# Router logits and turned tokens taken from X times g, per-token norm factor applied later, with written-out expert rounds and a two-bank tail

**Profile.** One profiled execution on the slowest core, in us unless ns is written; L12 is line 12 of the kernel. 1 busy time (PEld: TensorE's weight loads), 2 busy tenths in 40 slices (PEclk: granted clock), 3 DMA queues, 4 the chain that ended last, 5 costly groups with the idle time before them and its releaser, 6 DMA issues.

```text
span 1755.8 us, 22566 instructions
## 1 busy us (share of the span) xinstructions
PE 1636.2 (93%) x8490; PEld 1369.6 (78%) x8491; DVE 1281.9 (73%) x1213; ACT 945.6 (54%) x835; POOL 96.9 (6%) x119
## 2 busy tenths in 40 slices
PE   5979878999988987999999999999999999999996
PEld 2469778999978776788888788888788888888884
DVE  7966345566354436688888788888798888888884
ACT  2022034443344423677676677676577776776773
POOL 2660010200010000000000000000000000000000
PEclk8986589999988567999999999999999999999999
DMA  1000065955555002599898799998899998999990
GB/s 64 20 6 1 7 239 163 255 203 175 174 163 198 1 1 97 216 365 364 340 362 318 300 359 368 338 363 312 307 359 362 345 357 318 340 363 356 348 362 32
DMA packets 61647, 422.24 MB, mean 240 GB/s; under 512 B 8142, under 2 KB 8294, under 8 KB 11505
## 3 DMA queue, kind: packets, MB, share of 16 engines
q1 hardware_dynamic: 58496, 411.03, 61.8%
q0 software_dynamic: 3056, 9.85, 2.9%
HBM read 413.97 MB, written 6.88 MB: 240 GB/s over the span
## 4 chain that ended last, share of the span: by engine, by line
PE 90%; DVE 6%; ACT 2%; issue 1%; DMA 1%; SPq 0%; DVEq 0%; ACTq 0%
PE ps L1419 24%; PE ps L1420 24%; PE ps L1421 24%; PE ps L1326 3%; PE ps L1308 1%; PE ps L1627 1%; PE ps L1616 1%; DVE WL L998 1%; PE ps L1397 1%; PE ps L1398 1%; PE ps L1411 1%; PE ps L1372 1%; PE ps L1507 1%; PE ps L1347 1%; ACT WH L518 1%
## 5 line engine op out<-in xcount | busy, mean ns | idle before, releaser
L998 DVE TENSOR_TENSOR WL<-raw,WH 128x2048 fp32r<-128x2048 f32 x387 | 885.8, 2292 | 221.9 <-ACT WH L518 216.8
L518 ACT CAST WH<-raw 128x2048 fp32r<-128x2048 f32 x387 | 739.1, 1911 | 198.1 <-PE ps L1421 194.4
L1419 PE MATMUL ps<-WH,XEH 128*128 128x512 f32 x896 | 360.0, 402 | 9.8 <-issue 6.2
L1420 PE MATMUL ps<-WL,XEH 128*128 128x512 f32 x896 | 355.7, 397 | 0.0
L1421 PE MATMUL ps<-WH,XEL 128*128 128x512 f32 x896 | 355.5, 397 | 0.0
L1419 PEld LDWEIGHTS ps<-WH,XEH 128*128 128x128 f32 x896 | 169.3, 189 | 48.8 <-issue 10.4
L1421 PEld LDWEIGHTS ps<-WH,XEL 128*128 128x128 f32 x896 | 169.4, 189 | 41.3
L1420 PEld LDWEIGHTS ps<-WL,XEH 128*128 128x128 f32 x896 | 169.4, 189 | 38.6
L1419 PE MATMUL ps<-WH,AFH 128*128 128x512 f32 x448 | 179.3, 400 | 2.0 <-DVE WL L998 2.0
L1421 PE MATMUL ps<-WH,AFL 128*128 128x512 f32 x448 | 177.6, 396 | 0.0
L1420 PE MATMUL ps<-WL,AFH 128*128 128x512 f32 x448 | 177.5, 396 | 0.0
(11 more groups left out here) (363 smaller groups left out, 1995.7 us busy)
## 6 DMA issues: line engine op xcount, KB each, us to landing
raw<-in_we SPq DMA_DIRECT2D x336, 1024.0 KB, 5.0
raw<-in_wd SPq DMA_DIRECT2D x51, 1024.0 KB, 5.0
bias_rows<-SC POOLq DMA_DIRECT2D x1, 3072.0 KB, 36.1
BIAS<-bias_rows POOLq DMA_DIRECT2D x16, 128.0 KB, 9.6
X<-in_xT SPq DMA_DIRECT2D x1, 1056.0 KB, 5.2
out_yT<-XN SPq DMA_DIRECT2D x2, 528.0 KB, 2.7
out_ks<-KCT POOLq DMA_DIRECT2D x1, 1024.0 KB, 5.0
out_vs<-VC POOLq DMA_DIRECT2D x1, 1024.0 KB, 9.8
```

What stands on the lines that cost most here:

```text
L518: a.copy(WH[tile[2] % SPLIT][:, :], raw[slot_][:, :]).then_inc(sem("hi_made"), 1)
L998: v.tensor_tensor(WL[tile[2] % SPLIT][:, :], raw[tile[2] % RING][:, :], hi_, ALU.subtract)\
L1419: t_.matmul(out, sh, mh, start=first, stop=False)
L1420: t_.matmul(out, sh, ml, start=False, stop=False)
```

**Timings so far.**

| | us |
|---|---|
| median of 3 runs | 1764.06 (1761.0 to 1765.47) |
| the profiled execution, its own time | 1757.56 |
| its span, first to last instruction | 1755.8 |
| PE busy | 1636.2 (93%) |
| DVE busy | 1281.9 (73%) |
| ACT busy | 945.6 (54%) |
| mean granted TensorE clock, share of full | 0.928 |

**Computes.**

```python
def rmsnorm(x, g):
    y = x * lax.rsqrt(jnp.mean(x * x, axis=-1, keepdims=True) + EPS)
    return y * g

x = x + o @ w_o[j]                       # output projection
h = rmsnorm(x, g_ffn[l])
logits = h @ w_router                    # 8 logits for each token
top_v, top_i = lax.top_k(logits, 2)
gates = softmax(top_v)
for e in range(8):                       # every expert; comb is the gate, or 0
    out = out + comb[..., e:e + 1] * swiglu(h, w_gu[e], w_down[e])
x = x + out
return rmsnorm(x, g_final)
```

**Patch.** Seven things are changed together.
- In the output projection DVE makes XN = X times g of each finished chunk at once. PE makes for each chunk the sum of squares (32 equal rows of bank 4) and the 8 logits (rows 32 to 39 of bank 4, router weights stationary, 264 tokens moving), and turns the chunk's 256 prompt tokens. These logits and tokens lack the norm factor.
- After the projection ACT copies the 40 rows out (ST), PE turns them into token order, DVE copies them (LGS), ACT takes the root of a 128 x 3 array, DVE its reciprocal (rtok). Top-2 works on the unscaled logits; the gap before the Exp is multiplied by rtok; ACT's and DVE's split of the turned tokens multiplies by rtok.
- The order of the halves is HT_ORDER, DSP is made by three wider instructions, the first gather runs in two halves of four chunks into banks 4 to 7, its split too, and the first product needs only the first half; XE2 and the gates come behind it. `hi` and `lo` of tile 53 move behind the routing.
- ACT's table load for Exp is issued ahead of the split of the tokens.
- The loop over experts is written out for all eight, with constants in place of registers (`number`).
- For the last expert YEH, YEL, scatter and addition go by halves, the first half in banks 0 to 3, the second in 4 to 7, and neither waits for the other's addition.
- The last norm starts with the first half of X, squares into XN with no buffer wait, without drain and `moe_done`; the output is stored in four parts.

```diff
-HT_BANK = (1, 2, 5, 6, 7, 0)
+HT_BANK = (5, 7, 6, 2, 0, 1)
+HT_ORDER = ((0, 0), (1, 0), (2, 0), (0, 1), (1, 1), (2, 1))
...
+        def number(eng, value):
+            return value if isinstance(value, int) else eng.snap(value)
...
@@ SP @@
-            for k in range(2):
-                sp.wait_ge(sem("xn_ready"), 4 * KC + 4 * (k + 1))
-                sp.dma_start(yT[:, 4 * k:4 * k + 4, :], XN[:, 4 * k:4 * k + 4, :]).then_inc(sem("y_stored"), 16)
+            for k in range(4):
+                sp.wait_ge(sem("xn_ready"), 3 * KC + 2 * (k + 1))
+                sp.dma_start(yT[:, 2 * k:2 * k + 2, :], XN[:, 2 * k:2 * k + 2, :]).then_inc(sem("y_stored"), 16)
...
@@ ACT @@
-                if n == NDENSE - 1:
-                    norm_root(3)
-                hi(dense(n + SPLIT))
+                if n < NDENSE - 1:
+                    hi(dense(n + SPLIT))
+            act.wait_ge(sem("logits_made"), 1)
+            act.wait_ge(sem("st_cleared"), 1)
+            a.copy(ST[:, 0:NT], ps[0:LO + E, 4, 0:NT]).then_inc(sem("routing_kept"), 1)
+            act.wait_ge(sem("routing_ready"), 1)
+            a.activation(root3[:, :], LGS[:, :, 0], ACT.Sqrt, bias=epsb[:, :], scale=1.0 / D)\
+                .then_inc(sem("root_ready"), 1)
+            table_ahead(ACT.Exp)
             act.wait_ge(sem("kv_stored"), 64)
+            act.wait_ge(sem("rstd_ready"), 4)
+            for n, (t, hf) in enumerate(HT_ORDER):
...
+                a.activation(dst, ps[0:rows, HT_BANK[2 * t + hf], :], ACT.Copy, scale=rtok[0:rows, t:t + 1])\
+                    .then_inc(sem("hth_ready"), 1)
+            act.wait_ge(sem("gap_ready"), 1)
+            a.activation(r4[:, :, :], r3[:, :, :], ACT.Exp).then_inc(sem("gexp_ready"), 1)
+            hi(dense(NDENSE - 1 + SPLIT))
...
+            act.wait_ge(sem("gathered"), 1)
+            a.copy(XEH[:, 0:4, :], gathered(0, 4, 2)).then_inc(sem("first_xeh"), 1)
+            act.wait_ge(sem("gathered"), 2)
+            a.copy(XEH[:, 4:8, :], gathered(0, 6, 2)).then_inc(sem("xeh_ready"), 1)
+            act.wait_ge(sem("xel_ready"), 1)
+            a.copy(XE2[:, :, :], gathered(1, 4)).then_inc(sem("second_kept"), 1)
+            expert_gate_up(0, 0)
+            for e in range(E):
+                expert_rest(e, kind_of_next(e), e // 2)
...
-            norm(4, sem("moe_done"), lambda c: 1)
+            for c in range(KC):
+                if c % 4 == 0:
+                    act.wait_ge(sem("x_added"), number(act, any_more * 2 + c // 4))
+                a.activation(XN[:, c, :], X[:, c, :], ACT.Square).then_inc(sem("squared"), 1)
+            norm_root(4)
@@ DVE @@
+            for n in range(O0, NDENSE):
...
+                for c in (c0, c0 + 1):
+                    dve.wait_ge(sem("resid_o"), c + 1)
+                    v.tensor_scalar(XN[:, c, :], X[:, c, :], vec[:, G_FFN1, c:c + 1], None, ALU.mult)\
+                        .then_inc(sem("xg_ready"), 1)
+                if n < NDENSE - 1:
+                    lo(dense(n + SPLIT))
...
+            dve.wait_ge(sem("routing_turned"), 1)
+            v.tensor_copy(LGS[:, :, :], ps[:, 3, 0:3 * (LO + E)].rearrange("p (t e) -> p t e", t=3))\
+                .then_inc(sem("routing_ready"), 1)
...
+            dve.wait_ge(sem("rstd_ready"), 4)
+            ht_lo(0)
+            ht_lo(1)
             dve.wait_ge(sem("pos_made"), 1)
...
+            v.tensor_tensor(DSP[:, 0:2, :].rearrange("p t (e n) -> p t e n", e=2),
+                            slots.to_broadcast([P, 2, 2, P]), wide_pos(P, slice(0, 2), [P, 2, 2, P]), ALU.is_equal)\
+                .then_inc(sem("dispatched"), 4)
+            for base in (0, LO):
+                v.tensor_tensor(DSP[base:base + TS, 2, :]...
+            for n in range(2, 6):
+                ht_lo(n)
...
+                v.tensor_tensor(XEL[:, c4, :], gathered(0, 4 + 2 * i, 2), XEH[:, c4, :].bitcast(F32), ALU.subtract)\
+                    .then_inc(sem("first_xel") if i == 0 else sem("xel_ready"), 1)
+            lo(dense(NDENSE - 1 + SPLIT))
+            dve.wait_ge(sem("gexp_ready"), 1)
...
-            dve.drain()
-            v.memset(cnt[:, 0:1], 0.0).then_inc(sem("moe_done"), 1)
@@ PE @@
+            def sum_and_logits(c):
+                pe.wait_ge(sem("squared"), KC * 3 + c + 1)
+                t_.matmul(ps[0:LO, 4, 0:NT], ones[:, 0:LO], SQ[:, c % 2, :], start=(c == 0), stop=(c == KC - 1))\
+                    .then_inc(sem("sq_summed"), 1)
...
+                pe.wait_ge(sem("xg_ready"), c + 1)
+                mm = t_.matmul(ps[LO:LO + E, 4, 0:NT], WR[:, c, :], XN[:, c, :], start=(c == 0), stop=(c == KC - 1))
...
                 if n > O0:
                     for c in range(2 * (n - O0) - 2, 2 * (n - O0)):
-                        norm_part(3, c)
+                        sum_and_logits(c)
+                        turn_tokens(c)
...
+            def scatter_last(r):
+                pe.wait_ge(sem("gs_split"), number(pe, r + 1))
+                for i in range(2):
+                    pe.wait_ge(sem("ye_split"), number(pe, 2 * r + (i + 1)))
+                    scatter_half(i, 4 * i)
...
-            with pe.Fori(0, E // 2 - 1) as e2:
-                expert_rest(pe.snap(e2 * 2), "second")
-                expert_rest(pe.snap(e2 * 2 + 1), "pair", e2)
-            expert_rest(pe.snap(zero + (E - 2)), "second")
-            expert_rest(pe.snap(zero + (E - 1)))
+            pe.wait_ge(sem("dispatched"), 8)
+            for i in range(2):
+                pe.wait_ge(sem("ht_ready"), 3 * i + 3)
+                for c in range(4 * i, 4 * i + 4):
+                    mm = gather_chunk(ps[:, 4 + c // 2, (c % 2) * 2 * P:(c % 2 + 1) * 2 * P], c)
+                mm.then_inc(sem("gathered"), 1)
+            expert_gate_up(0, 0)
+            for e in range(E):
+                expert_rest(e, kind_of_next(e), e // 2)
```

More of the change, by code:

```diff
@@ L258, in tokens, with kind_of_next, gathered @@
             return P if t < 2 else TS
-        def gathered(half):
-            return ps[:, 0:4, :].rearrange("p b (c n) -> p (b c) n", c=2)[:, :, half * P:half * P + P]
+        def kind_of_next(e):
+            return None if e == E - 1 else "pair" if e % 2 else "second"
+        def gathered(half, bank=0, banks=4):
+            return ps[:, bank:bank + banks, :].rearrange("p b (c n) -> p (b c) n", c=2)[:, :, half * P:half * P + P]
         loaded = [sem(f"tile_loaded_{i}") for i in range(RING)]
@@ L1165, in _ @@
+            link(v.scalar_tensor_tensor(out=POS[:, :, :], in0=before, scalar=1.0, in1=SELM[:, :, :],
                                         op0=ALU.add, op1=ALU.mult))
             link(v.tensor_scalar(POS[:, :, :], POS[:, :, :], -1.0, None, ALU.add))
[L1168 to L1171 removed]
@@ L1571, in _ @@
                     for c in range(2 * (n - O0) - 2, 2 * (n - O0)):
-                        norm_part(3, c)
+                        sum_and_logits(c)
+                        turn_tokens(c)
             for c in range(KC - 2, KC):
-                norm_part(3, c)
-            pe.wait_ge(sem("root_ready"), 4)
-            pe.wait_ge(sem("router_loaded"), 16)
-            for k in range(KC):
-                pe.wait_ge(sem("xn_ready"), 3 * KC + k + 1)
-                for t in range(3):
-                    rows = tokens(t)
-                    mm = t_.matmul(ps[0:rows, 3, t * E:(t + 1) * E], XN[:, k, t * P:t * P + rows], WR[:, k, :],
-                                   start=(k == 0 and t == 0), stop=(k == KC - 1), skip_group_check=True)
@@ L1585, in _ @@
             for t in range(3):
                 rows = tokens(t)
-                for hf in range(2):
-                    for k in range(4):
-                        mm = t_.transpose(ps[0:rows, HT_BANK[2 * t + hf], k * P:(k + 1) * P],
-                                          XN[:, 4 * hf + k, t * P:t * P + rows], ident[:, :])
-                    mm.then_inc(sem("h_turned"), 1)
-            pe.wait_ge(sem("sel_ready"), 1)
-            for t in range(3):
-                rows = tokens(t)
-                out = ps[0:rows, 4, t * E:(t + 1) * E]
-                for u in range(t):
-                    t_.matmul(out, ones[:, 0:rows], SELM[:, u, :], start=(u == 0), stop=False)
-                t_.matmul(out, tri[0:rows, 0:rows], SELM[0:rows, t, :], start=(t == 0), stop=True)
@@ L1600, in _ @@
-            for t in range(3):
-                rows = tokens(t)
-                mm = t_.matmul(ps[0:1, 4, 3 * E:4 * E], ones[0:rows, 0:1], SELM[0:rows, t, :],
+                mm = t_.matmul(ps[0:1, 3, pos0 + 3 * E:pos0 + 4 * E], ones[0:rows, 0:1], SELM[0:rows, t, :],
                                start=(t == 0), stop=(t == 2))
             mm.then_inc(sem("pos_made"), 1)
-            pe.wait_ge(sem("hth_ready"), 6)
             def gather(n_spread, experts=2):
@@ L1710, in _ @@
                         r = pe.value_load(plan[0:1, bass.ds(i + 2 * E, 1)], min_val=E, max_val=E + 4)
-                        gather(pe.snap(r * 4 + 4), 1)
+                        gather(number(pe, r * 4 + 4), 1)
```

(5 more changed lines are left out.)

307 lines of the change are left out of this document (170 added, 137 removed).

**Effect.** Run time went down by 2.2%.

The changed kernel takes 1722.70 us (median, 1720.61 to 1726.32) where the kernel before takes 1761.96 (1758.63 to 1765.47): the ratio is 0.9779, 95% interval [0.9762, 0.9796], 39.3 us less. The forecast was 1733.7, 30.4 less, in a range from 1723 to 1746; the time lies at its lower edge, 0.3 us outside. The two profiled executions, which the rows describe, differ by 36.1 us (1757.56 and 1721.48) and their spans by 36.5 (1755.8 and 1719.3).

The account below looks back on a forecast made before the run. The prediction took PE to bound the kernel (93% of the span busy) and gained where it was not fed or ran at half clock: 15.3 routing + 9.5 rounds + 5.6 tail = 30.4, so 1764.06 became 1733.7 us, range 1723 to 1746.

Parts of the forecast that it names:

- The case that was given 0.58: Whole kernel: the main forecast of 1733.7 us holds, within its own range of 1730 to 1738 us.
- the second rival: Projection and routing: the array overlaps a chunk's sum and logits, 3.6 us less on PE, 1730.1 us; chance 0.12.
- Output projection: Added logits and transposes for chunks 0 to 3 and form switches end the projection later: 2.7 + 0.65 us.
- a change of form: Output projection on PE: each switch of the array's form between differing output rows costs 0.08 us, between 0 and 0.2.
- Chunks 4 to 7: After the projection, PE's sums, logits and transposes for these chunks plus switches take 5.1 us, to 680.3.
- Selection to gather: Routing: from 680.3 the selection stands at 683.5, and the gather can start at 687.9.
- Gather and first product: Gather takes 7.0 us, first product starts at 694.9 without its slow start (1.6 gained), 0.5 lost at tile 54.
- Routing in sum: Projection's end through first product: 14.2 + 1.6 - 0.5 = 15.3 us gained, between 10 and 19.
- Rounds: Experts written out: two loop turns, each 3.1 us idle and 1.6 slow pace, go; 9.5 us gained, lower bound 6.2.
- the third rival: Experts: loop turns cost nothing net because something else holds the round after them, 1743.2 us; chance 0.08.
- the fourth: Experts: straight code starves PE's instruction fetch, each stop costing 4.7 us, 1818 us in all; chance 0.03.
- Tail: Last product's end to span's end: halved scatter, earlier norm and quarter stores end it 5.6 us earlier (3.5 to 8).

Follow-up runs that it names:

- e4: Changed kernel with the old norm, logits and routing put back, new rounds and tail kept: 1747.13 us, ratio 0.9905.
- e1: Changed kernel with the loop over pairs of experts put back on PE, ACT and DVE: 1733.46 us, ratio 0.9836.
- e5: Changed kernel with a transpose put between the norm sum and the logits of every chunk: 1729.88 us, single execution.
- e6: Changed kernel with 12 and 13 constant matmuls added on PE while it waits for the selection and selection matrix: 1725.19 us, ratio 0.9787.
- e9: e10 plus 7 and 11 constant matmuls in PE's routing waits, ACT's tile 53 cast behind XEH, and DVE's gates and plan later: 1718.50 us, ratio 0.9758.
- e3: Kernel before with only the expert loop written out for all eight on PE, ACT and DVE: 1750.86 us, ratio 0.9932.
- e1b: Changed kernel with the loop over pairs of experts put back on PE alone: 1731.67 us, single execution.
- e2: Changed kernel with the whole old tail put back (scatter, squares through the two-chunk buffer, two stores): 1730.59 us, ratio 0.9822.
- e10: e7 with the branch turned round, so the last norm stands in the straight path on PE, ACT and DVE: 1720.52 us, ratio 0.9767.
- e7: Changed kernel reading the number of rounds into registers before expert 7's last waits, beside the last product: 1721.97 us, ratio 0.9773.

**Why the prediction was right, and where it was wrong.**

The direction, the bound (PE) and all three places were right; the forecast's sum of 30.4 stands against 36.1 in the profiled executions. The case that was given 0.58, 1730 to 1738 us, did not come, and the second rival alone, 1730.1, does not reach the measured time either. Step by step:

- **Output projection**, forecast +3.35: measured +2.5 between the two profiles, +2.0 where the clock came up alike (e4 28.0, e1 30.0). The step that failed is "adds, for each chunk, a logits matmul ... so 0.445": the logits cost nothing, as they run beside the sum. Against it stands the size of a change of form, 0.08 in the forecast, 0.13 in e5. A chunk cost 0.93 - 0.445 = 0.485 more than before, four of them 1.9.
- **Chunks 4 to 7**, forecast 5.1: 3.5 (673.17 to 676.70). The same step; the second rival's mechanism holds, and its 3.6 us are about what e5 shows when the added changes of form are taken off. It had a chance of 0.12 where the forecast had 0.58; the rows of before could not tell, as they show no such pair.
- **Selection to gather**, forecast 3.2 and 4.4: 2.9 and 4.4. Exp's table ahead of the split is nearly free: 1.28 us of load and no drain behind it (677.73, 679.02, 679.13), as the forecast took from the earlier trace rows, and DVE then waits 0.32 for the first turned tokens (679.91).
- **Gather and first product**, forecast 7.0, no slow start, 0.5 lost at tile 54: 7.2 (6.1 in other executions), none, and 0.2. At full clock the gather takes 4.9 (e6, e9), where the prediction's 40 x 0.12 is 4.8 and not 4.7.
- **Routing in sum**, forecast 15.3: 18.2 between the profiles, 21.0 in the pair of e4 and the changed kernel. Its upper bound of 19 did not foresee that the old routing itself varies by 2.6 with the clock.
- **Rounds**, forecast 9.5: 10.0 (e1), 9.4 (e3), 10.6 (e1b). Right in size and in reason, idle time and slow pace behind it; the third rival (no gain) and the fourth (starved fetch) are out.
- **Tail**, forecast 5.6: 7.8. Two terms were mis-sized: the branch on PE, priced at 3.1 like a turn of the loop, is 2.36 with its reading, and the sums, "I take 5.0", took 3.83, full clock throughout. That is 1.9 of the 2.2. The second is partly luck: e4 and e6 have the same tail code and took 5.63 and 5.51 for these sums, so that the new tail lies between 18.8 and 21.0 us and the old one (before, e2, e3) between 26.8 and 27.6.
- **From profile to median.** The forecast took its 30.4 from the median. Of the measured 39.3 the profiles show 36.1, of which 1.15 come from ahead of the projection. The rest, 3.2, lies in where the profiled executions stand among the others: before's was 4.4 under its median, the changed one's 1.2.

So the error of 11.0 us (1733.7 to 1722.7) is made of 2.8 for the routing and the experts, 2.2 for the tail, 1.15 ahead of the projection, 3.2 less 0.4 (what lies around the spans) for the base, and 2.1 because the median of before came down from 1764.06 to 1761.96 with more runs.

**What to carry to other kernels.**

A loop whose turn stops the bounding engine costs the stop and the slow pace behind it, which one look at that engine's waits and at the record durations behind the stop priced well here (9.5 forecast, 9.4 to 10.6 measured). A factor that commutes with a linear step can be applied after it, and a positive factor of a token does not change which of its logits are largest; here that took a whole norm off the path, and the small matmuls that it moved under other work were cheaper still, as the two that fill different columns of the array ran at the same time. After such a change the next limits are small and named by the timeline (here a jump, a cast that stands ahead in a queue, a gather at half clock), and each was worth a microsecond or two only where all that waits beside it moved too: e6 alone gained nothing, e9 3 us, 1.1 of them by the tail that it shares with e10.

**What the runs showed of the hardware that was not expected.**

- Two fp32 matmuls of 32 and 8 output columns, into different rows of one bank, begin within 0.02 us of each other (673.17 and 673.17, 675.48 and 675.50); a chunk takes 0.93 us with them adjacent and 1.62 with a transpose between them.
- PE's loop over two experts stops 3.1 to 4.0 us at each turn, while its dense loop shows no stop at all. Two views of the kernel before: the stretch of one turn of the first (us: length, then busy time and records of PE and its weight loads), and all that PE waited for from 255 to 430, which holds the second; both waits end by 303.96, where it starts.

```profile
979.47:1236.50 257.03, 255.37 (x1158) 207.27 (x1158) 220.06 (x136) 179.44 (x119) 0.00 (x0) 0.99 0.89 342
```

```profile
PE ps L1419 <- DVE XNL L782: 4.9, 1, 4.9
PE ps L1308 <- ACT SQ L440: 1.1, 1, 1.1
```

A turn of the dense loop is 6 tiles of 48 matmuls, 288, a quarter of 1158. The Trainium skill, "Runtime: NRT & Kernel Launch", section "Instruction fetch mechanics", gives 2048 instructions as the size of PE's instruction memory and states that a taken branch whose target is not in the current 2-page window waits for a fetch. If the window is the whole of the 2048, the two loops agree with it: a turn of the first holds 1158 matmuls and as many weight loads, one of the second 288 and as many. If it is two of the page's blocks of 256 instructions, the second loop would wait too, and it does not. No kernel with another length of body was tried, so this stays an explanation, not a finding.
- Behind the last product, reading one number into PE's registers cost 1.04 us (e7 against the changed kernel), and jumping over an arm that is not taken added 0.98 (e10 against e7).
- Identical code reaches the output projection between 643.7 and 647.9 in different executions, with a mean granted clock from 100 to 200 us of 0.72 where it comes by 645.3 and of 0.67 to 0.69 where it comes from 646.1 on. The sixteen records of the last sums took 3.83 to 5.63 in one and the same tail code, and 6.18 to 7.05 behind the longer idle time of the old one. In a kernel of many short stretches, comparing profiles means comparing stretches whose clock came up alike.
